# Scores of four K pages in one 512-column product, eight K page buffers, and a new order of group loads

### Which function is being tuned?

```python
def fox_sample(q, k, v, logf, k_past, v_past, logf_past):
    rev = lax.cumsum(lp32, axis=1, reverse=True) - lp32
    lg_past = jnp.einsum('bqhd,bkhd->bhqk', q, k_past) * scale
    lg_past = lg_past + cn_t[..., :, None] + rev_t[..., None, :]
    lg_new = ...                       # the same for the 8 new tokens, causal
    p = jax.nn.softmax(jnp.concatenate([lg_past, lg_new], axis=-1), axis=-1)
    return einsum('bhqk,bkhd->bqhd', p[..., :past], v_past) + einsum('bhqk,bkhd->bqhd', p[..., past:], v)

def ssd(x, dt, a, bm, cm, h0):         # per chunk of 128 tokens
    cs = lax.cumsum(dt * a)
    decay = jnp.where(causal, jnp.exp(cs[:, :, :, None] - cs[:, :, None, :]), 0.0)
    y_diag = einsum('bctsg,bctsgr,bcsgrp->bctgrp', cb, decay, xc)
    y_off = einsum('bctgn,bcgrpn,bctgr->bctgrp', cc, h_prev, jnp.exp(cs))
```

### What does the change do?

The eight products of a bank now take four pages at once (512 columns, read from four neighbouring buffers), so the bank waits for all four pages first and frees them together. K has eight page buffers; the room comes from `ov`, which now lies over a part of `pr`, and the gather order follows from RK. The copy of the running sums for the decay of the outputs is no longer loaded: ScalarE makes it from `csb` in two instructions of 64 partitions. The sums of group g+2 are loaded earlier in the turn than the rest of its group. At the start of the stage the group parameters have a semaphore of their own, the loads of the first queries and constants stand ahead of the first group's, and VectorE's first convolution waits for the parameters alone.

```diff
-    RK, RV = 6, 4
+    RK, RV = 8, 4
-    NLOAD = 16 * (1 + 8 + 1)
+    NLOAD = 16 * (1 + 4 + 1)
...
+        ov = pr[:, 0:2, :].rearrange("p a n -> p (a n)")
-        ov = sb("e_ov", [P, DA])
...
+                def load_sums(g):
+                    for i in range(SR):
+                        row = dr["cs"][SR * g + i:SR * g + i + 1, :]
+                        sp.dma_start(csb[:, g % 2, i, :], row.to_broadcast([P, T])).then_inc(loaded[g % 2], 16)
+
                 def load_group(g):
                     k = g % 2
...
-                    for i in range(SR):
-                        row = dr["cs"][SR * g + i:SR * g + i + 1, :]
-                        sp.dma_start(csb[:, k, i, :], row.to_broadcast([P, T])).then_inc(loaded[k], 16)
-                        sp.dma_start(csj[64 * (i % 2):64 * (i % 2) + 64, k, i // 2, :], row.to_broadcast([64, T])).then_inc(loaded[k], 16)
...
-                sp.dma_start(gc[:, :, :], io["group_par"].rearrange("g p n -> p g n")).then_inc(const_in, 16)
+                sp.dma_start(gc[:, :, :], io["group_par"].rearrange("g p n -> p g n")).then_inc(gc_in, 16)
+                load_new(0)
+                sp.dma_start(ident[:, :], io["ident"]).then_inc(const_in, 16)
                 sp.dma_start(tf[:, :, :], dr["facg"].rearrange("g p n -> p g n")).then_inc(const_in, 16)
-                load_group(0)
-                for dst, src in ((ident, "ident"), (mask_p, "mask_st"), (mask_s, "mask_ss"), (seqm, "seqm"), (ones, "ones"),
+                for dst, src in ((mask_p, "mask_st"), (mask_s, "mask_ss"), (seqm, "seqm"), (ones, "ones"),
                                  (sel, "sel_hq"), (maskn, "mask_new")):
                     sp.dma_start(dst[:, :], io[src]).then_inc(const_in, 16)
-                load_new(0)
+                load_sums(0)
+                load_group(0)
                 load_v(0)
                 load_new(1)
+                load_sums(1)
                 load_group(1)
...
                     sp.dma_start(dr["ssm_sT"][g], h0[:, k, :, :]).then_inc(s_st, 16)
+                    if g < 6:
+                        load_sums(g + 2)
...
-                dve.wait_ge(const_in, 144)
+                dve.wait_ge(gc_in, 16)
                 for a in range(4):
                     conv(0, a)
                 query(0)
                 forget_sums(0)
+                dve.wait_ge(const_in, 128)
...
-                    nc.scalar.activation(csj[:, k, :, :], csj[:, k, :, :], ACT.Exp)
+                    for h in range(2):
+                        rows = slice(64 * h, 64 * h + 64)
+                        nc.scalar.activation(csj[rows, k, :, :], csb[rows, k, h::2, :], ACT.Exp)
...
-                    for c in range(4 * u, 4 * u + 4):
-                        m = PAGES * b + c
-                        pe.wait_ge(k_in[m % RK], 16 * (m // RK) + 16)
-                        for j in range(8):
-                            last = nc.tensor.matmul(bank[:, (c % 4) * PAGE:(c % 4 + 1) * PAGE], qp[:, j * P:(j + 1) * P],
-                                                    kr[:, m % RK, j * P:(j + 1) * P], start=(j == 0 and c % 4 == 0), stop=False,
-                                                    skip_group_check=True)
-                        last.then_inc(k_used, 1)
+                    m = PAGES * b + 4 * u
+                    for i in range(m, m + 4):
+                        pe.wait_ge(k_in[i % RK], 16 * (i // RK) + 16)
+                    for j in range(8):
+                        last = nc.tensor.matmul(bank.rearrange("p (c n) -> p c n", n=PAGE), qp[:, j * P:(j + 1) * P],
+                                                kr[:, m % RK:m % RK + 4, j * P:(j + 1) * P], start=(j == 0), stop=False)
+                    last.then_inc(k_used, 4)
...
-                pe.wait_ge(const_in, 144)
+                pe.wait_ge(const_in, 128)
```

More of the change, by code:

```diff
@@ L709, in mamba_and_samples @@
         loaded = [tl.sem(f"c_loaded{k}") for k in range(2)]
+        gc_in = tl.sem("c_gc_in")
         raw_in = tl.sem("c_raw_in")
@@ L1156, in _ @@
                     act.wait_ge(o_out, g + 1)
-                    nc.scalar.mul(ov[:, :], e_ps[:, 0:2, :].rearrange("p a n -> p (a n)"), st[:, 11:12]).then_inc(oc_out, 1)
+                    nc.scalar.mul(ov, e_ps[:, 0:2, :].rearrange("p a n -> p (a n)"), st[:, 11:12]).then_inc(oc_out, 1)
                     if g < 7:
@@ L1241, in scores @@
                     bank = e_ps[:, u, :]
-                    for c in range(4 * u, 4 * u + 4):
-                        m = PAGES * b + c
-                        pe.wait_ge(k_in[m % RK], 16 * (m // RK) + 16)
-                        for j in range(8):
-                            last = nc.tensor.matmul(bank[:, (c % 4) * PAGE:(c % 4 + 1) * PAGE], qp[:, j * P:(j + 1) * P],
-                                                    kr[:, m % RK, j * P:(j + 1) * P], start=(j == 0 and c % 4 == 0), stop=False,
-                                                    skip_group_check=True)
-                        last.then_inc(k_used, 1)
-                    nc.tensor.matmul(bank, sel[:, :], rev[:, 512 * u:512 * u + 512], start=False, stop=True,
-                                     skip_group_check=True).then_inc(s_out, 1)
+                    m = PAGES * b + 4 * u
[5 more added lines that the diff above has]
+                    last.then_inc(k_used, 4)
+                    nc.tensor.matmul(bank, sel[:, :], rev[:, 512 * u:512 * u + 512], start=False, stop=True).then_inc(s_out, 1)
                 def turn(b, u):
```

### What did one profiled run look like?

How to read it: one execution, slowest core, us unless ns; L and a number is a source line. 1 busy time by engine, 2 the same in 40 slices (tenths; PEclk the granted TensorE clock), 3 DMA queues, 4 the chain that set the end, 5 groups by cost and what they waited for, 6 DMA issues and landing times. The chain is left out here.

```text
span 5737.2 us, 60069 instructions
## 1 busy us (share of the span) xinstructions
PE 4354.0 (76%) x23669; PEld 3471.5 (61%) x23669; DVE 3383.5 (59%) x4563; ACT 846.3 (15%) x1202; POOL 1651.5 (29%) x1721
## 2 busy tenths in 40 slices
PE   8999999999588898989999899898999930000000
PEld 7999999999566566679879755555555520000000
DVE  2322222222356555543345488888879779998898
ACT  2212222222111121132235100000000000000000
POOL 0000000000244444300001022222222257777775
PEclk9999999999798998999999899999999965555555
DMA  3333322322455666543556599999999989999998
GB/s 147 118 115 106 106 102 102 104 102 95 123 198 179 224 201 218 174 178 107 179 162 225 195 384 421 418 401 418 421 421 420 421 347 409 410 393 382 373 385 332
DMA packets 342308, 1465.81 MB, mean 255 GB/s; under 512 B 86532, under 2 KB 117172, under 8 KB 202152
## 3 DMA queue, kind: packets, MB, share of 16 engines
q0 software_dynamic: 177888, 995.21, 44.3%
q1 hardware_dynamic: 133400, 435.05, 21.2%
q10 hardware_dynamic: 30768, 32.11, 1.7%
HBM read 1366.90 MB, written 94.75 MB: 255 GB/s over the span
## 5 line engine op out<-in xcount | busy, mean ns | idle before, releaser
L2183 DVE SCALAR_TENSOR_TENSOR i_acc<-i_row,i_cf,i_acc 128x2048 f32<-128x2048 f32 x571 | 1344.8, 2355 | 202.8 <-DMA i_row<-in_expert_v,i_ei 147.4
L1990 PE MATMUL i_p_h<-i_xT,i_ut 128*128 128x384 f32 x4096 | 1328.6, 488 | 35.8 <-DMA i_ut<-in_u_tiles 31.2
L1990 PEld LDWEIGHTS i_p_h<-i_xT,i_ut 128*128 128x128 f32 x4096 | 780.6, 191 | 581.6 <-DMA i_ut<-in_u_tiles 33.0
L2299 POOL DMA_INDIRECT i_row<-in_expert_v,i_ei x576 | 581.4, 1009 | 629.9 <-DVE i_acc L2183 464.9
L233 PE MATMUL a_acc<-a_xh,a_wh 128*128 128x288 f32 x3104 | 671.8, 298 | 29.0 <-DVE a_wl L456 24.3
L233 PE MATMUL a_acc<-a_xh,a_wl 128*128 128x288 f32 x3104 | 664.9, 296 | 0.0
L233 PE MATMUL a_acc<-a_xl,a_wh 128*128 128x288 f32 x3104 | 664.5, 296 | 0.0
L233 PEld LDWEIGHTS a_acc<-a_xh,a_wh 128*128 128x128 f32 x3104 | 499.0, 189 | 40.5 <-issue 36.8
L233 PEld LDWEIGHTS a_acc<-a_xh,a_wl 128*128 128x128 f32 x3104 | 500.3, 189 | 0.0
L233 PEld LDWEIGHTS a_acc<-a_xl,a_wh 128*128 128x128 f32 x3104 | 500.2, 189 | 0.0
L2174 DVE CUSTOM_DVE_ANT_0 i_row<-i_row,i_acc 128x2048 f32<-128x2048 f32 x192 | 432.1, 2285 | 106.7 <-DMA i_row<-in_expert_u,i_ei 105.0
(11 more groups left out here) (307 smaller groups left out, 5641.2 us busy)
## 6 DMA issues: line engine op xcount, KB each, us to landing
i_ut<-in_u_tiles SPq DMA_DIRECT2D x128, 1024.0 KB
a_w<-in_w_in SPq DMA_DIRECT2D x97, 1024.0 KB
f_w<-in_w_out SPq DMA_DIRECT2D x32, 1024.0 KB, 5.1
f_w<-in_w_query SPq DMA_DIRECT2D x32, 1024.0 KB, 5.2
tmp_uT<-a_out POOLq DMA_DIRECT2D x97, 288.0 KB, 2.4
tmp_Ha<-i_ho ACTq DMA_DIRECT2D x128, 192.0 KB
f_w<-in_w_bs SPq DMA_DIRECT2D x16, 1024.0 KB, 4.9
c_csb<-tmp_cs SPq DMA_DIRECT2D x32, 288.0 KB
```

The lines of the kernel that those rows point to most:

```text
L1990: last = nc.tensor.matmul(p_h[:, e % 2, 0:ND], ut[:, e % 4, k * P:(k + 1) * P], xT[:, k, :], start=(k == 0), stop=(k == KT - 1))
L2183: v.scalar_tensor_tensor(acc, row[:, m % R, :], cf[:, j, k:k + 1], acc, ALU.mult, ALU.add).then_inc(row_used, 1)
L2299: pool.indirect_dma_start(row[:, m % R, :], None, table, bass.IndirectOffsetOnAxis(index, axis=0)).then_inc(row_in[m % R], 16)
```

### How fast was the old version?

| what | value |
|---|---|
| time, median of 3 runs | 5726.15 us (5725.98 to 5736.55) |
| profiled execution: its time / its span | 5739.11 us / 5737.2 us |
| TensorE busy (share of the span) | 4354.0 us (76%) |
| VectorE busy | 3383.5 us (59%) |
| ScalarE, GpSimd busy | 846.3 us (15%), 1651.5 us (29%) |
| q0 (gathers), share of 16 DMA engines | 44.3% |
| turn of the fused stage, 2015 to 2130 us: TensorE, VectorE busy | 102.75 us, 67.49 us of 115 us |
| the same turn: granted TensorE clock, DMA share | 0.89, 0.63 |
| fused stage: first issue, last product of its last transposes | 1511.17 us, after 2447.8 us |

### What was expected?

TensorE was taken to set the stage's pace. The terms -6 -30 -15 -11 +17 gave -45 us, taken as 42, so 5684 us, 8 times in 10 between 5658 and 5709 us; faster 0.90.

### Did it help?

New time over old: 1.0098, so slower.

The change made the kernel slower: 5786.19 us median of 10 runs (5765.98 to 5796.69) against 5727.71 us (5717.37 to 5736.96), a ratio of 1.0098 with a 95% interval of 1.0084 to 1.0113. The forecast was 5684 us.

The account below looks back on a forecast made before the run.

Parts of the forecast that it names:

- The step that failed: Whole stage, some 900 us, about 115 us per group: TensorE sets its pace and loses time in the four score banks.
- the terms of 30 and 15 us: Score banks: 30 of 39.7 us idle between small records goes, and about 15 us of busy time from spread-out single records.
- 51 us less: Score products: 6 us from streaming over 32 banks, 30 us of idle time and 15 us of busy time saved.
- The V pages' term: Eight K pages gathered ahead of V page 8: V lands some 2.5 us later, seven times, 17 us given back.
- The start's term: Stage start: VectorE's first convolution waits for its own parameters, not 13.42 us for the last constant; 11 us saved.
- Little waiting for the four pages of a bank: K page loads: 9.6 us for four, against about 13 us between a bank's end and the bank needing them.
- The slower case that was named: Third and fourth banks each wait some 7 us for the last gather: 112 us against 62 us gains, 5776 us; slower 0.05.

### Why was the prediction wrong?

The main cause of the slowdown is what eight K buffers did to the chain of gathers on GpSimd, not the products. While the small gathers of the forget values run (16 a turn, for the next sequence), TensorE's posts, the rises of the semaphores that VectorE waits for, come late: 4.2 and 12.6 us in one turn before the change, 12.5 and 23.9 us in the same turn after it. I call such a stretch a hold. With six K buffers the chain paused 1.9 to 2.6 us ahead of K page 14, a post came through, and the turn's third chunk of Mamba products went on. Eight buffers took that pause away, and in six of seven turns that chunk was held to the chain's end; TensorE stood 122.9 us in seven such waits for VectorE's matrix, of which the kernel before has none. The changed kernel took 1.0098 times the time before; with one wait more on GpSimd, which puts a pause back ahead of page 14, it took 0.995 times.

Point by point:

- The step that failed is that TensorE sets the stage's pace, so that its idle time between small score products, and their spread, can go (the terms of 30 and 15 us). That idle time did go (42.3 us to 14.5 us), and the busy time fell from 273.4 us to 239.1 us. But it had been the face of a hold in which VectorE waited too: before the change it stood 106.6 us, in 14 waits, two a turn, for late posts (rows "remote": a semaphore rose with no instruction's end beside it) before it could take up a chunk's outputs. A faster TensorE reached the same wall sooner, and the score half of a turn, first score to first V product, took 5.0 us more, 35 us over seven turns, where 51 us less were forecast. With 128-column products put back and eight buffers kept, the score products were idle for 106.6 us (the same figure by chance), the third chunk went on 50.3 us into one turn as against 50.1 us, and the ratio was still 1.0076. The two ratios' intervals overlap, so with eight buffers and the hold the product form by itself is worth nothing that these runs can tell.
- The forecast let eight buffers cost only some later V pages: it followed what two more gathers delay, and not what a gather's wait for a buffer had been good for. From six buffers to eight (with page by page products and the changed loads on both sides, the gather order following, and the tile `ov` moved to make the room) the time rose from 5714.86 us to 5782.62 us. That pause was in the main the hold's own doing: the release that ended it came 1.0 to 3.0 us after the page's last product.
- The V pages' term was too small: from the first V product to the end of the last took 3.4 us a turn more, 24 us over seven turns, where 17 us were forecast. Waits for V pages make up 10.5 us of it (22.9 to 33.4 us); the rest was not traced to one wait. The pause does not bring this term back (48.7 us with it, 47.4 without).
- The start's term was too large: 3.4 us came of 11. With the loads' part alone the first scores came 10.5 us earlier; in the full change the first bank waited 10.82 us for K pages, four of which it takes at once. With eight buffers and products page by page they came 10.2 us earlier.
- Little waiting for the four pages of a bank was forecast, and in the later turns this held: the wait for K pages is 10.8 us in the whole stage, all of it in the first bank. The slower case that was named, banks three and four waiting for their last gather, did not occur. Its 5776 us lie near the measured time by chance; the kernel was slower in a way that was not on the list.

The loads of z and of the old states, the nearest rival for the hold, were cleared: without them the kernel took 5804.05 us (one run), and VectorE's late posts stayed. Without the later forget gathers it took 5654.64 us (one run; the kernel before 5739.12 us beside both) with DMA engines as full (share 0.97), and the waits were gone: the score half took 47.2 us, against 61.1 us before the change and 66.1 us after it. Loads of instructions are no rival either: in four of the seven held turns the changed kernel's trace has none inside the hold.

Not settled: by what path a forget gather delays a post of TensorE. The profile models a product's end, so a product that ends late and a post that travels late are not told apart. Each of these gathers fetches 16 rows of 512 bytes, where a page's gather fetches 128 rows of 4 KB; whether the size of its rows, their number or the place they go to matters was not tried. Nor was the kernel before with a longer pause, with its forget gathers first or without the later ones, so how the two kernels, and the two forms of products, compare without any hold rests on the last turn alone, where nothing is gathered ahead (84.7 us against 86.2).

### What carries over to other kernels?

Before a buffer is added, look at what the wait for the old buffer did: an engine that paused there may have let others through. Where one engine's idle rows say "issue" (nothing in the profile explains the wait) while another's say "remote" in the same stretch, look for one cause on a third engine: move or leave out that engine's work, before the idle engine is made faster. Place small gathers where few waits between engines are on the critical path, and break a long chain of them just ahead of the post that matters most: pauses that ended 9.9 to 15.9 us into a turn did not help here, those that ended 20.8 to 30.8 us into it did.

### What did the runs show of the hardware?

In one turn of the changed kernel two posts from TensorE to VectorE took 12.5 us and 23.9 us from the product's recorded end, in the stretch with forget gathers. Without these gathers VectorE started at 2004.85 us, 0.03 us after the product's recorded end, while the DMA engines moved much the same (383 GB/s, 381 GB/s in the held stretch). Nor did the hold end with the DMA traffic: over its last 5.5 us, in which the last small gathers ran out, the DMA share was 0.02. A post to GpSimd was late as well: in the kernel before, a page's release reached it 1.0 to 3.0 us after the page's last product in the turns with forget gathers, and 0.3 us after it in the one without.

In that stretch the products themselves kept their pace: 16 records of 512 columns took 7.03 us from 2065.46 us, beside full DMA engines (share 0.98), and 7.03 us in the quieter bank before it (share 0.75). The Trainium skill, "SBUF — State Buffer", section "SBUF: two separate sides", has it that the engines' ports and the DMA's are disjoint, so that a transfer does not slow a compute operation; the trace agrees for the products' pace.

The small form was slowed in the hold where the large one was not: single records of 128 columns came up to 2.8 us apart (from 2077.08 to 2079.89 us with the products put back), while a bank of 16 large records ran through without a gap. The large bank had ended by 2072.5 us, though, before the small records were furthest apart.
